# Four moves in the order of an eight-core streaming encoder step: B powers, own columns, the sample's turn and a gate projection

## The diff under test

The bodies that are moved stay the same. On TensorE, the eight `b_powers` all come behind tile 8; `turn_sample` and `chunk_states(3)` come behind the q2 projection and pair 10; the gs0 projection comes between pair 13 and `scores(0)`. ScalarE and VectorE follow in their own sequences. ScalarE issues the load of the own columns behind the Toeplitz eviction, ahead of two squares and a rounding. The banks are dealt anew.

```diff
--- before.py
+++ after.py
@@ -150,7 +150,7 @@
 VTILES = [(1, 2), (2, 3), (0, 1), (5, 4)]
 
 
-HOLD = {f"u{t}": 2 * KT + FIRST for t in range(FIRST)} | {"u4": 4, "u5": 4, "u6": 4, "u8": 14, "u9": 5}
+HOLD = {f"u{t}": 2 * KT + FIRST for t in range(FIRST)} | {"u4": 4, "u5": 4, "u6": 4, "u8": 18, "u9": 5}
 
 
 def order():
@@ -174,18 +174,18 @@
     uses += frames(0, 1, 2, 3)
     for k in range(KT):
         uses += [(f"ac{k}", ("ada_copied", k + 1)), (f"as{k}", ("gscale_set", k + 1))]
-    uses += frames(4, 5, 6) + [("brow", ("bias_set", 1))] + frames(7) + [("bsum", ("bias_step", 4))] + powers(0, 1, 2, 3)
-    uses += frames(8) + powers(4, 5, 6, 7) + halves(0, 0) + frames(9) + halves(0, 1) + frames(10) + [("nc0", ("mean", 1))] + states(0)
+    uses += frames(4, 5, 6) + [("brow", ("bias_set", 1))] + frames(7) + [("bsum", ("bias_step", 4))] + frames(8)
+    uses += powers(0, 1, 2, 3, 4, 5, 6, 7) + halves(0, 0) + frames(9) + halves(0, 1) + frames(10) + [("nc0", ("mean", 1))] + states(0)
     uses += frames(11) + [(f"tz{g}", ("kt_set", g + 1)) for g in range(2)] + frames(12) + states(1)
     uses += frames(13, 14, 15) + inputs(1) + [("v", ("v_copied", 1))]
     uses += [("su", ("su_out", 1)), ("vt", ("v_ready", 1)), ("vs", ("v_ready", 2))] + states(2)
-    uses += [("k", ("cos_part", 1)), ("q0", ("cos_part", 2)), ("q1", ("cos_part", 3)), ("uts", ("us_turned", 1))]
-    uses += states(3)
-    uses += [("q2", ("cos_part", 4)), ("q3", ("cos_part", 5))] + [(f"ga{i}", ("gate", i + 1)) for i in range(4)]
+    uses += [("k", ("cos_part", 1)), ("q0", ("cos_part", 2)), ("q1", ("cos_part", 3)), ("q2", ("cos_part", 4))]
+    uses += [("uts", ("us_turned", 1))] + states(3)
+    uses += [("q3", ("cos_part", 5))] + [(f"ga{i}", ("gate", i + 1)) for i in range(4)] + [("gs0", ("gate", 5))]
     scores = lambda t: [(f"s{t}_{j}", ("exped", 4 * t + n + 1)) for n, j in enumerate(PAIRS)]
     uses += scores(0) + [(f"y{a}", ("gelu", 2 * a + 2)) for a in range(4)]
     for t in range(4):
-        uses.append((f"gs{t}", ("gate", 5 + t)))
+        uses += [(f"gs{t}", ("gate", 5 + t))] if t else []
         uses += [(f"pt{t}_{a}", ("pt_dve" if a % 2 else "pt_act", 2 * t + a // 2 + 1)) for a in range(4)]
         uses += scores(t + 1) if t < 3 else []
         uses.append((f"o{t}", ("mixed_a", t + 1)))
@@ -896,10 +896,8 @@
             bias_row()
             frames_tile(7)
             bias_sum()
-            for n in range(4):
-                b_powers(n)
             frames_tile(8)
-            for n in range(4, 8):
+            for n in range(8):
                 b_powers(n)
             turn_inputs(0, range(4))
             frames_tile(9)
@@ -925,11 +923,11 @@
             project_whole("q0")
             ada_pair(8)
             project_whole("q1")
-            turn_sample()
             ada_pair(9)
-            chunk_states(3)
             project_whole("q2")
             ada_pair(10)
+            turn_sample()
+            chunk_states(3)
             project_whole("q3")
             ada_pair(11)
             project_whole("ga0")
@@ -939,6 +937,7 @@
             ada_pair(12)
             project_whole("ga3")
             ada_pair(13)
+            project_whole("gs0")
             pe.wait_ge(E["roped"], 5)
             pe.wait_ge(E["v_ready"], 2)
             pe.wait_ge(E["masks_set"], 2)
@@ -964,7 +963,8 @@
                                        kt8(slot(("cout", c0 + half)))[:, at, :], start=False, stop=True)
                 mm.then_inc(fills(f"y{a}"), 1)
             for t in range(4):
-                project_whole(f"gs{t}")
+                if t:
+                    project_whole(f"gs{t}")
                 turn_probs(t)
                 if t < 3:
                     scores(t + 1)
@@ -1272,9 +1272,9 @@
             round_frames(14)
             out(11)
             set_toeplitz()
+            load_own()
             square_frames(14, 15)
             round_frames(15)
-            load_own()
             out(12)
             out(13)
             out(14)
@@ -1304,6 +1304,7 @@
             gather(2)
             for i in range(4):
                 gate_tanh(f"ga{i}", i)
+            gate_tanh("gs0", 4)
             exps(0)
             act.wait_ge(E["masks_set"], 2)
             for a in range(4):
@@ -1316,7 +1317,8 @@
             act.wait_ge(*filled("y1"))
             act.dma_start(x, t_in["xw"][:, :, KVH:SAMP]).then_inc(E["x_loaded"], 16)
             for t in range(4):
-                gate_tanh(f"gs{t}", 4 + t)
+                if t:
+                    gate_tanh(f"gs{t}", 4 + t)
                 if t == 2:
                     gather(3)
                 turned(t)
@@ -2051,10 +2053,10 @@
             rotate(1)
             cos_part("q1", 2)
             rotate(2)
+            cos_part("q2", 3)
+            rotate(3)
             turned_sample()
             turn_states(3)
-            cos_part("q2", 3)
-            rotate(3)
             recurrence(3)
             cos_part("q3", 4)
             rotate(4)
@@ -2070,10 +2072,12 @@
                 gate(f"ga{i}", i)
                 if i == 1:
                     set_mod(2)
+            gate("gs0", 4)
             maxima(0)
             for t in range(4):
                 normalise(t)
-                gate(f"gs{t}", 4 + t)
+                if t:
+                    gate(f"gs{t}", 4 + t)
                 if t == 2:
                     gather(3)
                 turned(t)
```

## The computation

```python
z = (rms_norm(x, g) * (1 + scale) + shift) @ w_in_even      # shift, scale, gate = c @ w_ada + b_ada
q, k, v, g_a, u, g_s = split(z)
o_a = sliding_window_attention(rope(q), rope(k), v, sinks)   # layer 0, mixer A
h_t = abar * h_{t-1} + (B_bar u)_t                           # layer 0, mixer B: complex diagonal states
o_s = glu(gelu(C h + D u))
x = x + gate * (concat(o_a * silu(g_a), o_s * silu(g_s)) @ w_out_even)
b, c, hv, g_c = split(norm(x) @ w_in_odd)                    # layer 1: short convolution over c * hv
x = x + gate * ((silu(g_c) * b * conv3(c * hv)) @ w_out_odd)
y = rms_norm(x, final_g)
```

## Baseline

| | before |
|---|---|
| median of 3 runs | 481.14 us |
| the profiled execution's own time | 482.89 us |
| its span on the slowest core (all cores 465.4 to 481.1) | 481.1 us |
| TensorE (PE) busy | 433.7 us, 90% |
| VectorE, ScalarE, GpSimd busy | 297.3, 179.7, 119.9 us |
| PE waits for ScalarE's `u_rows` L1091 at `b_powers`, L656 | 4.0 us, once |
| PE waits for ScalarE's `u_rows` L1082 (shifted own columns), L770 | 1.1 us, once |
| PE waits for ada weights in ada_pair, L568 | 7.9 us, twice (longest 4.0) |
| PE waits for the scratch, L959 (`y` groups) | 1.1 us, once |
| ada and dense weights, median from issue to landing | 6.8 and 5.1 us |

### Its profile

One profiled execution on the slowest core, in us unless ns is written; L12 is line 12 of the kernel. 1 busy time (PEld: TensorE's weight loads), 2 busy tenths in 40 slices (PEclk: granted clock), 3 DMA queues, 4 the chain that ended last, 5 costly groups with the idle time before them and its releaser, 6 DMA issues.

```text
span 481.1 us, 8686 instructions; the slowest of 8 cores (465.4 to 481.1 us)
## 1 busy us (share of the span) xinstructions
PE 433.7 (90%) x3444; PEld 350.5 (73%) x3446; DVE 297.3 (62%) x622; ACT 179.7 (37%) x375; POOL 119.9 (25%) x82
## 2 busy tenths in 40 slices
PE   3799999699998797869999999999899999998991
PEld 2577676588887365638675667777599999998980
DVE  3554999987892978496337824223587586445533
ACT  3432356653501604023365633211343433334410
POOL 1400021020400000000000241110048797885710
PEclk9999999899999899789999969999999999999995
DMA  8996885729787466744867258687807654551003
GB/s 222 314 328 207 260 254 169 263 78 319 211 227 114 180 225 173 278 174 155 305 220 287 98 184 311 229 286 275 329 14 298 183 181 172 174 180 43 1 0 89
DMA packets 37804, 96.33 MB, mean 200 GB/s; under 512 B 5220, under 2 KB 16516, under 8 KB 37636
## 3 DMA queue, kind: packets, MB, share of 16 engines
q1 hardware_dynamic: 30624, 89.26, 56.6%
q10 hardware_dynamic: 7140, 6.52, 4.6%
HBM read 90.22 MB, written 5.55 MB: 199 GB/s over the span
## 4 chain that ended last, share of the span: by engine, by line
PE 62%; DMA 12%; DVE 10%; issue 6%; SPq 5%; ACT 2%; POOL 1%; POOLq 0%; DVEq 0%; ACTq 0%
PE banks L770 16%; PE banks L602 11%; PE banks L603 10%; PE banks L604 10%; DMA raw<-in_ada 6%; SPq L496 4%; PE banks L993 3%; PE banks L709 3%; DMA raw<-in_dense 3%; PE banks L568 2%; DMA raw<-ssm_scratch 2%; DMA raw<-in_cols 1%; POOL pair L1454 1%; PE banks L683 1%; SPq L538 1%
## 5 line engine op out<-in xcount | busy, mean ns | idle before, releaser
L1454 POOL TENSOR_TENSOR pair<-raw,pair 128x1024 fp32r<-128x1024 f32 x25 | 62.0, 2499 | 173.0 <-ACT pair L1057 173.0
L602 PE MATMUL banks<-hh,pair 128*128 128x262 f32 (+1 forms) x320 | 92.2, 288 | 2.5 <-DVE hl L1834 1.4
L604 PE MATMUL banks<-hh,pair 128*128 128x262 f32 (+1 forms) x320 | 91.2, 285 | 0.0
L603 PE MATMUL banks<-hl,pair 128*128 128x262 f32 (+1 forms) x320 | 91.1, 285 | 0.0
L602 PEld LDWEIGHTS banks<-hh,pair 128*128 128x128 f32 x320 | 60.5, 189 | 5.1 <-issue 4.5
L770 PE MATMUL banks<-u_rows,raw 128*128 128x264 f32 (+1 forms) x208 | 59.8, 445 | 2.3 <-DMA raw<-in_dense 1.2
L604 PEld LDWEIGHTS banks<-hh,pair 128*128 128x128 f32 x320 | 60.5, 189 | 0.0
L603 PEld LDWEIGHTS banks<-hl,pair 128*128 128x128 f32 x320 | 60.4, 189 | 0.0
L770 PEld LDWEIGHTS banks<-u_rows,raw 128*128 128x128 f32 x208 | 41.3, 203 | 21.8 <-issue 12.4
L1908 DVE SCALAR_TENSOR_TENSOR late<-banks,mod,late 128x6 f32<-128x6 f32 (+2 forms) x32 | 9.9, 350 | 37.0 <-PE banks L770 24.0
L602 PE MATMUL banks<-pair,hh 128*128 128x512 f32 x72 | 29.5, 409 | 0.1
(11 more groups left out here) (319 smaller groups left out, 861.3 us busy)
## 6 DMA issues: line engine op xcount, KB each, us to landing
raw<-in_dense SPq DMA_DIRECT2D x48, 512.0 KB, 5.1
raw<-in_ada SPq DMA_DIRECT2D x42, 512.0 KB, 6.8
raw<-in_nat SPq DMA_DIRECT2D x16, 512.0 KB, 7.0
raw<-in_cols SPq DMA_DIRECT2D x9, 512.0 KB, 5.4
coef<-in_dense SPq DMA_DIRECT2D x6, 512.0 KB, 5.3
cos_t<-in_dense SPq DMA_DIRECT2D x6, 512.0 KB, 4.6
sin_t<-in_dense SPq DMA_DIRECT2D x6, 512.0 KB, 4.8
late<-in_fold SPq DMA_DIRECT2D x4, 512.0 KB, 14.6
```

The lines of the kernel that those rows point to most:

```text
L602: pe.matmul(o, ah, bh, start=first_, stop=False)
L603: pe.matmul(o, ah, bl, start=False, stop=False)
L604: return pe.matmul(o, al, bh, start=False, stop=last_)
L1454: pool.tensor_tensor(low, slot(("dense", n)), hi.bitcast(F32), ALU.subtract)\
```

## Timing with the edit

The edit cost 4.8% of the run time.

The changed kernel takes 506.69 us (median of 4 runs, 503.3 to 509.98), the kernel before 481.64 us beside it. The ratio is 1.0475, interval 1.0409 to 1.054, some 23 us. In some executions the cores of one die show a lower granted clock and end some per cent later; every ratio and every mean of several executions here leaves these out, so this ratio rests on the runs at 503.3 and 504.49 us. The profiled execution took 503.3 us; its slowest core has a span of 501.5 us, and all cores 488.0 to 501.5.

The account below looks back on a forecast made before the run. TensorE, busy 90% of the span, was taken to set the end, so each move was priced by its TensorE wait. -5 - 1 + 3.4 + 7.3 + 2 = +6.7 us, taken a little lower: 487.0 us, range 480.0 to 493.0.

Parts of the forecast that it names:

- the sample's turn behind q2: Sample turn and states moved behind q2: only q2 (3.7 us) hides pair 10's second load; loss about 3.4 us.
- the B powers and the own columns: The two moves forecast as gains: about 5 us for the B powers, about 1 us for the own columns' earlier load.
- the waits behind the gs0 projection: Later waits can absorb some of the summed loss, so a little less than +6.7 us was taken.
- the gs0 projection put ahead of the scores: Between pair 13 and scores: TensorE stands over 8 us for gs0's weights, landing at about 243; loss about 7.3 us.
- the lower clock: At gs0, after so long a wait, TensorE runs at the lower clock: loss about 2 us.
- pair 10's second load: Issued only when pair 9 ends (196.1); without the states' cover, weights come at 203.3 against 199.9 us.
- The B powers behind tile 8: Tile 8 fills the last four transposes' 3.96 us wait for a bank ScalarE evicts; gain about 5 us.
- The earlier load of the own columns: TensorE waits only about 1.1 us for shifted columns, and Toeplitz stores must land too; gain about 1 us.

## Looking back

### Why the prediction was wrong: the direction was right, the sizes were not

The forecast was 487.0 us (480.0 to 493.0), slower. It came out slower, at 506.69 us, a ratio of 1.0475 (1.0409 to 1.054), some 23 us where the terms of the forecast summed to 6.7 us. Three steps failed: the sample's turn behind q2 was priced at 3.4 us and cost about 7, the B powers and the own columns were to gain 6 us and gained 2.5, and the waits behind the gs0 projection, which were to absorb some of the loss, added 3.8 us to it.

The main cause of the loss is the gs0 projection put ahead of the scores. TensorE runs its instructions in order, and gs0's weights can be asked for only when pair 13 (`ada_pair(13)`, the matmuls just ahead of it) has freed their slot, at 234.5 us, behind six loads from the scratch in SyncE's queue. So TensorE stood 10.4 us on core 0 (9.6 to 11.9 us over the eight cores), where before it went on with the scores and the y groups. Three runs show it: this move alone made the kernel 1.0293 times as long (1.0232 to 1.0355); the other three moves without it 1.0075 times (1.0038 to 1.0111); and all four moves, with nothing changed but gs0's weights loaded ahead of the scratch loads into the slot that pair 12 frees, 1.0043 times (1.0007 to 1.0079), with gs0 starting right behind pair 13. In the mean span of the eight cores the move costs 12.0 us by itself and 12.4 us on top of the other three.

Point by point, with the lengths of stretches as means over the 8 cores of the profiled executions:

- gs0 would lose 7.3 us by its wait and 2 us by the lower clock: right in mechanism, slightly too small. On core 0 the wait was 10.4 us, where the forecast had gs0's load land at about 243 us, right behind the scratch load ahead of it; it landed at 244.8. The stretch from pair 13 to the probabilities grew from 17.0 to 27.1 us, which holds both terms (9.3 forecast, 10.1 measured).
- Left out entirely was what comes behind: later waits were said to absorb some of the loss, and they added to it. The load of gs1, the next projection of its kind, waits for the slot of a scratch load which the y groups read, the weights of pair 14 are queued behind it, and the gs0 projection no longer stands between the y groups and pair 14. SyncE's queue stood 26.3 us for the y groups instead of 10.7, pair 14 waited 3.9 us on core 0 (1.3 to 4.6 over the cores, at most 0.9 before), and the stretch from the probabilities to the GLU grew by 3.8 us.
- The sample's turn behind q2 would cost 3.4 us, because pair 10's second load is no longer covered by the states. That was mis-sized: the move costs 6 to 7 us (the kernel with gs0 put back took 1.0075 times as long as before with this move and 0.9935 times without it; from pair 8 to the end of pair 13 it took 53.8 against 46.5 us). The step that failed is that q2 would find its own weights there. They are issued behind the first two scratch loads, at 182.75 us on core 0, and land at 192.9; before, the sample's turn and the chunk states gave them the time. q2 waited 5.06 us and then ran mostly at the lower clock (granted 0.55), 6.87 us instead of 3.83 (5.1 and 6.1 us in the mean of the cores), and the chunk states began 2.0 us behind the turned sample besides, an idle time for which the profile names no releaser. With q2's weights loaded first, q2's wait went down from 4.9 to 0.3 us in the mean, and pair 10 waited instead, 2.1 to 5.5 us on the eight cores, 4.2 in the mean, close to the forecast's 3.4; the stretch shrank only from 53.8 to 51.6 us. So that part of the forecast was there, hidden behind the longer wait.
- The B powers behind tile 8 would gain 5 us: the mechanism was right, the wait of 3.96 us went. But that was core 0's wait, and the mean of the eight was 3.3 us; and 1.17 us came back, since the turned inputs now wait for a bank that holds the B powers until ScalarE has copied them out. From the bias row to the Toeplitz rows the gain was 3.6 us (46.8 to 43.3), of which 1.1 us was lost again on the way to the sample inputs (43.9 to 45.1); the cause of this last loss was not shown. From the bias row to pair 8 the gain was 2.5 us; the B powers alone gave a ratio of 0.9951 (0.9917 to 0.9985).
- The earlier load of the own columns would gain 1 us: nothing was found. TensorE's wait for the shifted columns is 1.12 us as before, and with and without this move, beside the B powers, the ratios are 0.9935 and 0.9951 with overlapping intervals.

The forecast's terms sum to +6.7 us. Put in their place -2.5 (B powers and own columns), +7.8 (pair 8 to pair 13), +10.1 and +3.8 make +19.2 us in the mean over the cores. The time goes by the slowest core: the slowest spans of the two profiled executions lie 20.4 us apart (501.5 and 481.1 us), and the timed difference is some 23 us.

By the ratios gs0's move costs 2.9% by itself and 4.0% on top of the other three, by the stretches 12.3 and 12.8 us, and by the mean spans 12.0 and 12.4 us. The 4.0% rests on the slowest core of two executions of the changed kernel, timed apart from the others, so I don't read a joint effect from it.

What stays open: it was not tried which half of the cure did it, the other slot or the earlier place in the queue. With both, gs0's load left 3.3 us earlier, and it landed in at most 4.8 us where it had taken 10.3 us.

q2's weights took 10.1 us from issue behind two scratch loads, and gs0's 10.3 us behind six, against a median of 5.6 us for dense weights in the same kernel. The Trainium skill (DMA: Bandwidth & Descriptors, Queues, rings and completion order) says that on each DMA engine the descriptors of one issuing engine's row are consumed in ring order. The traces fit this, but they don't separate the order from other traffic of the same stretch.

### What to carry to other kernels

Where weights go through a ring of slots in a fixed order, moving a consumer forward without its load can turn the gain into a wait: ask first which reader frees the slot, and at what time the load is then issued (here 234.5 us, with or without the move). Work that is taken away from between two users of the ring was covering somebody's load, so look for the next load behind the moved block as well as for the one in front. If a consumer is moved, move its load with it; here that took the ratio from 1.0475 to 1.0043, and 14 us off the mean span of the cores (492.6 to 478.4 us), by a small edit of the order of the loads. What was left of the four moves together was still no gain: the two small moves alone gave 0.9935.

### What was not expected of the hardware

One execution spreads its cores by 14 to 16 us (465.4 to 481.1 us before, 488.0 to 501.5 after), in a kernel without any exchange between cores, and a single core's comparison misled: on core 0 the lead of 4.3 us was just used up at pair 13, but over all cores the changed kernel was 5.3 us behind there (107.7 + 46.2 = 153.9 us before, 105.2 + 54.0 = 159.2 after). And an idle stretch costs more than itself: behind waits of 5.06 and 10.4 us a projection of the same shape took 6.87 and 6.49 us, at granted clocks of 0.55 and 0.58, against 3.83 us at 1.00.
